# Attention projections in a fused two-network kernel: key tiles multiplied ahead of query tiles, value products placed inside the loop, all GLA input tiles beside the attention units

## What was changed

Key tiles come first in the weights and in the loop; the sums of the query tiles, their common root and its reciprocal come last; the value products are issued after the last query tile, ahead of the last two rotation matmuls; no GLA input tile is multiplied ahead of the attention units, so that all nine are in their `fill`. The number of products, norms and rotations is the same.

```diff
-    out["attn_in"] = cat(tiles(q), tiles(w[:, D:D + 256]), token_major(w[:, D + 256:]))
+    out["attn_in"] = cat(tiles(w[:, D:D + 256]), tiles(q), token_major(w[:, D + 256:]))
...
-            add(phase, "a" * KD + "v" * 4)
+            add(phase, "v" * 2 + "a" * KD + "v" * 2)
...
-            add(phase, "a" * 4 + "v" * 3)
+            add(phase, "v" + "a" * 4 + "v" * 2)
...
         # qk_pe
             for m in range(tiles + 2):
+                if m == tiles:
+                    values()
                 if m < tiles:
                     bank_free(pe, o0 + m)
                     multiply(pe, s0 + m, o0 + m, h_hi, h_lo, norm=norm if m == 0 else None)
...
-                    if j < nq:
-                        if j == 0 and k0:
-                            pe.wait_ge(qk_rms, k0)
+                    if j >= nk:
+                        pe.wait_ge(qk_rms, k0 + nk)
...
-                        pe.wait_ge(q_rooted, stage + 1)
-                        if j > nq:
-                            pe.wait_ge(qk_rms, k0 + j - nq)
+                        if j:
+                            pe.wait_ge(qk_rms, k0 + j)
+                        elif stage:
+                            pe.wait_ge(q_rooted, stage)
                         mm = pe.matmul(psum[SUMS][:, 0:T], K("head_ones"), sq[n % 2][:], start=True, stop=True)
...
         # qk_act
-                if m == nq:
+                if m == tiles:
                     act.wait_ge(qk_sum, n)
                     act.activation(q_root[:, 0:4 * nq], psum[SUMS][:, 0:4 * nq], ACT.Sqrt, bias=eps_sum).then_inc(q_rooted, 1)
-                if m > nq:
+                if 1 <= m <= nk:
...
         # qk_dve
-                if nq < m <= tiles:
+                if 1 <= m <= nk:
...
+                if m == tiles + 1:
+                    slot, cols = stage % 2, slice(0, 4 * nq)
+                    dve.wait_ge(q_rooted, stage + 1)
+                    link(dve.reciprocal(q_inv[slot][:, cols], q_root[:, cols]))
+                    link(dve.tensor_scalar(q_neg[slot][:, cols], q_inv[slot][:, cols], -1.0, None, ALU.mult))
...
-        EARLY = 2
+        EARLY = 0
...
-                qk_pe(pe, phase, t, KD, 10, att_dst(t), "swap16" if t == X else None, 10 * t, 2 * t, 0, att_sq, t,
-                      with_ada=True)
-                values_pe(pe, phase, 10, 1, first_tile[phase] + 10)
+                qk_pe(pe, phase, t, 2, 10, att_dst(t), "swap16" if t == X else None, 10 * t, 2 * t, 0, att_sq, t,
+                      lambda: values_pe(pe, phase, 10, 1, first_tile[phase] + 10), with_ada=True)
...
-                qk_pe(pe, phase, 2 + n, 4, 5, swa_dst, "swap32", 20 + 5 * n, 4 + n, 10 + 5 * n, swa_sq, 8 + 3 * n)
-                o = first_tile[phase] + 5
-                bank_free(pe, o)
-                bank_free(pe, o + 1)
-                multiply_tokens(pe, start[phase] + 5, o, 0, groups=KD, width=P)
+
+                def swa_values():
+                    o = first_tile[phase] + 5
+                    bank_free(pe, o)
+                    bank_free(pe, o + 1)
+                    multiply_tokens(pe, start[phase] + 5, o, 0, groups=KD, width=P)
+
+                qk_pe(pe, phase, 2 + n, 1, 5, swa_dst, "swap32", 20 + 5 * n, 4 + n, 10 + 5 * n, swa_sq, 8 + 3 * n,
+                      swa_values)
```

More of the change, by code:

```diff
@@ L189, in arrays @@
         qa = qa.reshape(D, 8, HD)[:, heads].reshape(D, 512)
-        out[f"b_swa_{n}"] = cat(tiles(qa), tiles(ka), tiles(va))
+        out[f"b_swa_{n}"] = cat(tiles(ka), tiles(qa), tiles(va))
         wide = np.zeros((D, P), w.dtype)
@@ L1105, in nsink_dve, with qk_pe @@
             link(dve.tensor_scalar(nsink[:, 16:32], V("swa_sink"), -1.0, None, ALU.mult))
-        def qk_pe(pe, phase, stage, nq, tiles, dst, swap, n0, k0, r0, sq, norm, with_ada=False):
-            s0, o0 = start[phase], first_tile[phase]
+        def qk_pe(pe, phase, stage, nk, tiles, dst, swap, n0, k0, r0, sq, norm, values, with_ada=False):
+            s0, o0, nq = start[phase], first_tile[phase], tiles - nk
             for m in range(tiles + 2):
+                if m == tiles:
+                    values()
                 if m < tiles:
@@ L1121, in qk_pe @@
                     pe.wait_ge(qk_sq, n + 1)
-                    if j < nq:
-                        if j == 0 and k0:
-                            pe.wait_ge(qk_rms, k0)
+                    if j >= nk:
+                        pe.wait_ge(qk_rms, k0 + nk)
                         for t in range(TT):
-                            mm = pe.matmul(psum[SUMS][:, 2 * (nq * t + j):2 * (nq * t + j) + 2],
+                            at = 2 * (nq * t + j - nk)
+                            mm = pe.matmul(psum[SUMS][:, at:at + 2],
                                            sq[n % 2][:, t * P:(t + 1) * P], K("head_ones")[:, 0:P:HD], start=True, stop=True)
                     else:
-                        pe.wait_ge(q_rooted, stage + 1)
-                        if j > nq:
-                            pe.wait_ge(qk_rms, k0 + j - nq)
+                        if j:
+                            pe.wait_ge(qk_rms, k0 + j)
+                        elif stage:
+                            pe.wait_ge(q_rooted, stage)
                         mm = pe.matmul(psum[SUMS][:, 0:T], K("head_ones"), sq[n % 2][:], start=True, stop=True)
@@ L1153, in qkv_ada_dve, with qk_act @@
                 ada_lo(dve, ADA_LATE + 2 * m - 2)
-        def qk_act(act, phase, stage, nq, tiles, dst, gain, n0, k0, sq, root, with_ada=False):
-            s0, o0 = start[phase], first_tile[phase]
+        def qk_act(act, phase, stage, nk, tiles, dst, gain, n0, sq, root, with_ada=False):
+            s0, o0, nq = start[phase], first_tile[phase], tiles - nk
             for m in range(tiles + 1):
@@ L1166, in qk_act @@
                     act.activation(sq[n % 2][:], bank, ACT.Square).then_inc(qk_sq, 1)
-                    if m < nq:
+                    if m >= nk:
                         act.activation(dst(m), bank, ACT.Copy, scale=gain(m)).then_inc(freed_a, 1)
-                if m == nq:
+                if m == tiles:
                     act.wait_ge(qk_sum, n)
                     act.activation(q_root[:, 0:4 * nq], psum[SUMS][:, 0:4 * nq], ACT.Sqrt, bias=eps_sum).then_inc(q_rooted, 1)
-                if m > nq:
+                if 1 <= m <= nk:
                     act.wait_ge(qk_sum, n)
@@ L1177, in qk_act, with qk_dve @@
                     split_hi(act, s0 + m + AHEAD)
-        def qk_dve(dve, link, phase, stage, nq, tiles, dst, gain, cos, sin, n0, k0, r0, root, with_ada=False):
-            s0, o0 = start[phase], first_tile[phase]
+        def qk_dve(dve, link, phase, stage, nk, tiles, dst, gain, cos, sin, n0, k0, r0, root, with_ada=False):
+            s0, o0, nq = start[phase], first_tile[phase], tiles - nk
             for m in range(tiles + 2):
@@ L1183, in qk_dve @@
                     qkv_ada_dve(dve, stage * 12 + m)
[L1184 to L1188, removed]
-                if nq < m <= tiles:
+                if 1 <= m <= nk:
                     n = n0 + m - 1
-                    dve.wait_ge(qk_rms, k0 + m - nq)
-                    if m > nq + 1:
+                    dve.wait_ge(qk_rms, k0 + m)
+                    if m > 1:
                         dve.wait_ge(*freed_by(o0 + m - 2))
@@ L2207, in att_dst @@
         def att_dst(t):
-            return lambda m: att_q[t][:, m, :] if m < KD else att_k[:, m - KD, t * T:(t + 1) * T]
+            return lambda m: att_q[t][:, m - 2, :] if m >= 2 else att_k[:, m, t * T:(t + 1) * T]
         def swa_dst(m):
-            return swa_q[:, m, :]
+            return swa_q[:, m - 1 if m else 4, :]
         def shift(layer, norm, t):
@@ L2358, in _ @@
                     all_squares(1, C)
-                qk_act(act, phase, t, KD, 10, att_dst(t), lambda m: V("q_gain"), 10 * t, 2 * t, att_sq, att_root,
-                       with_ada=True)
+                qk_act(act, phase, t, 2, 10, att_dst(t), lambda m: V("q_gain"), 10 * t, att_sq, att_root, with_ada=True)
                 for k in (10, 11):
@@ L2404, in _ @@
                 norm_act(act, 8 + 3 * n, None, start[f"b{n}_swa"])
-                qk_act(act, f"b{n}_swa", 2 + n, 4, 5, swa_dst, lambda m: V("swa_q")[:, n:n + 1], 20 + 5 * n, 4 + n,
-                       swa_sq, swa_root)
+                qk_act(act, f"b{n}_swa", 2 + n, 1, 5, swa_dst, lambda m: V("swa_q")[:, n:n + 1], 20 + 5 * n, swa_sq, swa_root)
                 split_hi(act, start[f"b{n}_swa"] + 5 + AHEAD)
@@ L2463, in _ @@
                 rot = ("cos_ax", "sin_ax") if t == X else (None, None)
-                qk_dve(dve, link, phase, t, KD, 10, att_dst(t), lambda m: V("k_gain"), *rot,
+                qk_dve(dve, link, phase, t, 2, 10, att_dst(t), lambda m: V("k_gain"), *rot,
                        10 * t, 2 * t, 0, att_root, with_ada=True)
@@ L2528, in _ @@
                 phase = f"b{n}_swa"
-                qk_dve(dve, link, phase, 2 + n, 4, 5, swa_dst, lambda m: V("swa_k")[:, n:n + 1], "cos_1d", "sin_1d",
```

(1 more changed line is left out.)

## What the kernel has to compute

```python
# first network, for x and for the context (the context isn't rotated)
q, k, v = split(h @ w_in, [1024, 1280])           # 16 query heads, 4 key and 4 value heads of 64
q = rms_norm(q.reshape(b, t, 16, 64), q_gain); k = rms_norm(k.reshape(b, t, 4, 64), k_gain)
qx, kx = apply_axial_rope(qx, ...), apply_axial_rope(kx, ...)
# second network, each block
q, k, v, gla_q, gla_k, gla_v, ... = split(h @ w_in, ...)   # 8 query heads, 2 key and 2 value heads of 64
q = apply_rope(rmsnorm(q, q_gain), cos, sin); k = apply_rope(rmsnorm(k, k_gain), cos, sin)
p = softmax([q @ k.T / 8 with window mask, sink]);  o = p @ v
```

## Where the time went without the edit

| what | value |
|---|---|
| time, median of 3 runs (lowest to highest) | 2694.71 us (2693.79 to 2696.62) |
| the profiled execution's own time, its span | 2696.1 us, 2694.3 us |
| TensorE matmul busy (share of the span) | 2484.7 us (92%) |
| VectorE busy, ScalarE busy, GpSimd busy | 1757.8 us (65%), 1423.8 us (53%), 269.3 us (10%) |
| mean granted TensorE clock of the core | 0.951 of full speed |
| chain of waits that ended last | PE 81%, DVE 9%, ACT 5%, issue 3%, DMA 2%, POOL 1% |

### Profiler output for the unedited kernel

How to read it: one execution, slowest core, us unless ns; L and a number is a source line. 1 busy time by engine, 2 the same in 40 slices (tenths; PEclk the granted TensorE clock), 3 DMA queues, 4 the chain that set the end, 5 groups by cost and what they waited for, 6 DMA issues and landing times.

```text
span 2694.3 us, 48971 instructions
## 1 busy us (share of the span) xinstructions
PE 2484.7 (92%) x19596; PEld 2339.4 (87%) x19596; DVE 1757.8 (65%) x2528; ACT 1423.8 (53%) x2261; POOL 269.3 (10%) x192
## 2 busy tenths in 40 slices
PE   5798998999999978679999989999999998998999
PEld 2674677999999977679999978989999998898999
DVE  6876755766766667867666554676666655566765
ACT  6465654765754744347555435455545543444553
POOL 2340000000001045620000000000000010000000
PEclk8998988999999998889999978999999998899999
DMA  7664412556555522125555622445565562245554
GB/s 293 229 240 171 141 63 95 187 183 209 199 189 175 170 95 91 66 78 190 202 202 193 208 99 71 172 157 172 193 205 195 191 214 79 87 157 172 174 200 141
DMA packets 114365, 441.09 MB, mean 164 GB/s; under 512 B 6832, under 2 KB 7856, under 8 KB 113712
## 3 DMA queue, kind: packets, MB, share of 16 engines
q1 hardware_dynamic: 114224, 439.15, 47.4%
HBM read 438.07 MB, written 1.05 MB: 163 GB/s over the span
## 4 chain that ended last, share of the span: by engine, by line
PE 81%; DVE 9%; ACT 5%; issue 3%; DMA 2%; POOL 1%; SPq 0%; ACTq 0%; DVEq 0%; POOLq 0%
PE bank L472 23%; PE bank L474 22%; PE bank L473 22%; PE bank L1223 3%; DVE w_lo L463 2%; PE bank L1238 2%; DMA raw<-in_ada 2%; ACT w_hi L454 1%; PE bank L1225 1%; PE bank L1246 1%; PE bank L1500 1%; DVE hx_rp L1599 1%; PE bank L568 1%; PE bank L1915 1%; PE bank L569 1%
## 5 line engine op out<-in xcount | busy, mean ns | idle before, releaser
L463 DVE TENSOR_TENSOR w_lo<-raw,w_hi 128x1024 fp32r<-128x1024 f32 (+2 forms) x730 | 886.8, 1221 | 515.5 <-ACT w_hi L454 514.0
L472 PE MATMUL bank<-h_hi,w_hi 128*128 128x256 f32 x3808 | 1090.7, 286 | 43.4 <-DVE h_lo L729 14.9
L473 PE MATMUL bank<-h_lo,w_hi 128*128 128x256 f32 x3808 | 1070.2, 281 | 0.0
L474 PE MATMUL bank<-h_hi,w_lo 128*128 128x256 f32 x3808 | 1069.6, 281 | 0.0
L454 ACT ACTIVATE w_hi<-raw 128x1024 fp32r<-128x1024 f32 (+2 forms) x730 | 746.0, 1029 | 398.9 <-PE bank L474 393.3
L472 PEld LDWEIGHTS bank<-h_hi,w_hi 128*128 128x128 f32 x3808 | 732.8, 192 | 56.1 <-issue 29.3
L473 PEld LDWEIGHTS bank<-h_lo,w_hi 128*128 128x128 f32 x3808 | 734.2, 193 | 1.3 <-issue 0.7
L474 PEld LDWEIGHTS bank<-h_hi,w_lo 128*128 128x128 f32 x3808 | 733.2, 193 | 0.0
L472 PE MATMUL bank<-act_hi,w_hi 128*128 128x256 f32 x1232 | 340.4, 276 | 0.0
L474 PE MATMUL bank<-act_hi,w_lo 128*128 128x256 f32 x1232 | 340.1, 276 | 0.0
L473 PE MATMUL bank<-act_lo,w_hi 128*128 128x256 f32 x1232 | 340.0, 276 | 0.0
(11 more groups left out here) (290 smaller groups left out, 3287.9 us busy)
## 6 DMA issues: line engine op xcount, KB each, us to landing
raw<-in_b_up SPq DMA_DIRECT2D x88, 1024.0 KB, 4.9
raw<-in_up SPq DMA_DIRECT2D x66, 1024.0 KB, 4.9
raw<-in_ada SPq DMA_DIRECT2D x48, 1024.0 KB, 5.0
raw<-in_b_down SPq DMA_DIRECT2D x48, 1024.0 KB, 4.9
raw<-in_down SPq DMA_DIRECT2D x36, 1024.0 KB, 4.9
raw<-in_hg_x SPq DMA_DIRECT2D x16, 1024.0 KB, 4.9
raw<-in_b_gla SPq DMA_DIRECT2D x16, 1024.0 KB, 4.9
raw<-in_b_ga SPq DMA_DIRECT2D x16, 1024.0 KB, 4.9
```

The costliest lines, as they stand in the source:

```text
L463: dve.tensor_tensor(w_lo[k % RING][:, 0:width], raw[p % RAW][:, place, 0:width], w_hi[k % RING][:, 0:width], ALU.subtract).then_inc(lo_rea ...
L472: pe.matmul(out_ap, a_hi, b_hi, start=start, stop=False)
L473: pe.matmul(out_ap, a_hi, b_lo, start=False, stop=False)
L474: return pe.matmul(out_ap, a_lo, b_hi, start=False, stop=stop)
```

## On the chip

Faster: a run takes 0.63% less time than it did.

The changed kernel takes 2678.91 us (median of 4 runs), the kernel before beside it 2694.25 us; the ratio is 0.9937, 95% interval 0.9916 to 0.9958, which is about 17 us or 0.6% less. One of the four runs, 11385.5 us, was disturbed and is left out of the ratio; the others took 2673.03, 2675.36 and 2682.47 us. The profiled execution is the one of 2682.47 us.

The account below looks back on a forecast made before the run. TensorE was taken to bound the blocks except where the key tile makes it wait, with VectorE busy most of the first projections. About 12 us from both blocks plus 7 from the projections made 19 less: 2676 us, range 2661 to 2690.

Parts of the forecast that it names:

- Key's chain under the query products: In the blocks: the key's root, reciprocal and rotation run under the query tiles' products, ending TensorE's 4.51 us idle.
- Values in 5 us instead of 10, and units some 13 us earlier: In the blocks: value products start at about 1588 at full clock, about 5 us; units start near 1600, not 1613.58.
- Given back, 3 to 4 us for the two tiles and 3 to 4 for the low clock: Loss per block: early GLA tiles moved into units, 3 to 4 us; low clock on the units' first tiles, 3 to 4.
- 5 to 7 us a block, 12 for both: Net gain after what is given back: 5 to 7 us in each block, about 12 us for both.
- 7 us from the projections of x and the context: Value products under VectorE's work win what VectorE later idles: 3 to 4 us in each projection, 7 in all.
- The way to slower: Low clock over several tiles in both blocks, slow value products, key reciprocals stalling x: near 2702 us; slower 0.04.

## Afterwards

### Why the prediction held, and where it was off

**Main cause.** The gain comes from the 48 value products of each block. In the kernel before they stood behind the last swaps, TensorE waited 4.51 us for VectorE's norm of the key tile and the rotation behind it, and they then ran at a granted clock of 0.50 in 10.5 us. Issued ahead of the last two swaps they fill that wait and run at 1.00 in 5.5 us. With that step alone, key tiles last and two GLA tiles ahead of the units as before, the kernel took 2667.2 us against 2696.6 of the kernel before (ratio 0.9885, 0.9869 to 0.9902), and its blocks were 12.75 and 9.15 us shorter: more than the whole change won (0.9937, 0.9916 to 0.9958; 7.45 and 4.62 us). The filled wait and the higher clock came together in every run, so their shares aren't told apart.

**Key's chain under the query products: seen, but not what paid.** The prediction gave the vanished wait to the key's new place, by which its norm runs under the query tiles' products. The wait did vanish. But with the values ahead of the swaps and the two tiles ahead of the units, key last and key first give the same block times (88.47 and 89.80 us against 88.38 and 89.75), and the whole kernels take 2667.2 and 2665.3 us. With the key first and the values behind the loop the kernel took 2689.9 us: swaps and sums alone kept TensorE busy for 2.36 of 5 us, the clock fell, and the values took 10.10 us again.

**Values in 5 us instead of 10, and units some 13 us earlier: held.** The value products took 5.5 us instead of 10.5; counted from the norm ahead of the mixer, the first block's units start 13.67 us earlier (35.68 against 49.35 us), the second's 11.90.

**Given back, 3 to 4 us for the two tiles and 3 to 4 for the low clock: the sizes held, one of them not for the reason given.** The first block's units grew from 51.8 to 58.0 us. The first step takes 8.19 us where the same step took 4.86, as the clock is 0.56 there: 3.3 us; the rest, 2.9 us, is put down to the two tiles. The prediction let these fill waits of about 2 us a step at the units' end, but the row it read (2.29 us) is VectorE's wait for TensorE. TensorE's own waits there, all in the last steps, summed to 3.99 us before and 3.01 after, so that the two tiles, 5.4 us of work at the higher clock, filled only 1 us of waits. That their price still came to 2.9 us is luck: in the kernel before, the longest of these waits was followed by the lower clock, and after the change that wait is gone and the same products run faster. The six products of that unit, before and after:

```profile
1658.20 1.29 PE L1238 MATMUL bank<-swa_v,swa_pt 128*128 128x64 f32 x6 [2.45 <-ACT swa_pt L1274]
```

```profile
1647.53 0.78 PE L1241 MATMUL bank<-swa_v,swa_pt 128*128 128x64 f32 x6
```

What the prediction did not draw from its own numbers is that this part of the change is a loss: with the two tiles back ahead of the units TensorE isn't idle for the 3.71 us, the clock stays at 1.00 up to the units, and the kernel took 2665.3 us; the blocks are 5.39 and 4.58 us shorter than with all nine tiles beside the units. The Trainium skill ("TensorE: Matmul & The Clock Gate", section "HAM oscillation — how this bites in real kernels") says that a wait between bursts of products can make the next burst start at the lower clock. The traces agree: 0.56 over the 8 us behind the wait of 3.71 us, 1.00 up to the units without it.

**5 to 7 us a block, 12 for both: held in the sum, 12.07 us.** The blocks gave 7.45 and 4.62 us, one above and one below what was forecast for each. After the change they take nearly the same (93.77 and 94.33 us); the kernel before had run its second block faster than its first (98.95 against 101.22), with a granted clock of 0.91 against 0.77 in the 6 us up to the first scores.

**7 us from the projections of x and the context: the term that was off.** They gave 2.99 us in the profiled execution; the kernel with the two tiles put back, the same up to that point, got there another 2.70 us earlier, so the term is about 3 to 6 and less certain than the blocks'. The prediction let the value products win 3 to 4 us in each projection. In x TensorE's waits for the rotations at the last two swaps did shrink, from 5.25 and 3.50 us to 1.14 at the last, but a wait of 5.28 us came behind them, for a remainder of the modulation weights. Before and then after:

```profile
114.40 1.19 PE L1138 MATMUL bank<-att_k,con 128*128 128x256 f32 x2 [5.25 <-DVE att_q_x L1201]
119.10 1.19 PE L1138 MATMUL bank<-att_k,con 128*128 128x256 f32 x2 [3.50 <-DVE att_k L1201]
```

```profile
127.17 0.66 PE L568 MATMUL bank<-ada_hi,c_wide 128*48 128x512 f32 x1 [5.28 <-DVE raw_lo L555]
```

In the context, where nothing is rotated, the pattern isn't the same: its longest wait behind the norm was for such a remainder before (4.38 us) and after (3.95). With the remainders left out in both kernels, which shortens passes on VectorE and GpSimd, the change won 9.90 us in this part: 7.33 in x and 2.36 in the context, counted from norm to norm and to the first scores, where it had won 1.45 and 1.31. A pass of the rotation that reads two operands from SBUF took 2.03 to 2.18 us when it began beside a remainder pass of GpSimd, and 0.42 to 0.43 without one. The Trainium skill ("SBUF — State Buffer", section "SBUF: two separate sides") says that VectorE, reading two operands from SBUF, and GpSimd lock one pair of ports against each other for whole instructions; the trace agrees, with these two durations.

**The way to slower: it did not come.** The prediction feared a low clock over several tiles, value products that fall to it too, and key reciprocals that stall x. The low clock lasted for one step, about 8 us, and the value products ran at 1.00. From norm to norm x took 84.96 us with the key last and the values inside the loop, and 84.46 and 86.57 us in two kernels with the key first and the same instructions there, so no cost of the key's place shows.

**Total.** Forecast 19 us, measured 17 by the ratio and 13.6 in the profiled execution, which lost 1.8 us behind the second block's units. In the profiled executions of the kernel with the two tiles put back, the one with only the values moved and the one with the values behind the loop, this last part took 372.3 to 372.9 us; what the 374.4 here came from wasn't tried.

### What to carry to other kernels

Put independent products ahead of the small matmuls that wait for another engine, not behind them: here they filled the wait and ran at the higher clock. Before the dependent chain itself is reordered, try that alone; here it gave more than the whole change. And when TensorE must wait for the start of a pipeline, keep a piece of work for just that hole, rather than spread everything into the pipeline's steps: here that was worth 5.39 and 4.58 us a block. Before you count on a wait to take in moved work, check whose wait the row shows.

### What the runs showed of the hardware

In the kernel with key tiles first and the values behind the loop, the clock fell without one long wait: with waits of 0.80 and 1.84 us and only sums and swaps between them (TensorE busy for 2.36 of 5 us) the next 10.10 us were at 0.50, although TensorE was busy throughout. The clock stayed at 0.50 for as long as the value products ran, 48 matmuls of 128 columns each with its own weight load, 10.5 us in the kernel before and as long in that run.

A 128 x 256 pass of VectorE on two operands in SBUF took 0.42 us alone and up to 2.18 us when it began beside a 128 x 1024 pass of GpSimd, in the changed kernel's projection of x.
